# Expert matrices of a mixture-of-experts trunk fetched by GpSimd gathers of 16 KB rows instead of plain SyncE transfers

## The chip, the core and the metric

The kernel runs on one core of a Trainium2 chip. The metric is the device time of one execution in microseconds (us). Engines are named as the profile names them: PE is TensorE, PEld its weight load, ACT ScalarE, DVE VectorE, POOL GpSimd, SP SyncE.

## The reference, cut to what matters

Two decoder layers over 512 tokens of width 1024. Each has a token mixer (latent attention, differential attention, a state-space scan, one output projection) and then a mixture of experts; a final norm follows. The change is in the experts:

```python
eid = g_sel * MOE_EXPERTS_PER_GROUP + e_top        # 2 of 32 experts for each token
# tokens are sorted by expert into blocks of 128 rows; expert e owns the block
def expert_block(args):
    xblk, e = args
    return (jax.nn.silu(xblk @ w_gate[e]) * (xblk @ w_up[e])) @ w_down[e]
```

Each expert has a gate and an up matrix of 1024 x 512 and a down matrix of 512 x 1024, float32, 2 MB each. Which experts get more than one block is known only once the routers have run. Each of the 32 has a first block, and blocks 32 and on hold what does not fit.

## The kernel before, in words

Blocks are worked off in pairs. A pair takes six matrices, numbered m = 0 to 5: gate and up of its first block, gate and up of its second, down of the first, down of the second. Each has a buffer of 16 KB in each partition: slots 0 and 1 are `RING`, slots 2 to 5 are `OV`, and matrix m lies in slot (m + 2) % 6. A matrix is used in two halves, so that a pair has 12 units v = 0 to 11, two for each matrix.

For each unit ACT rounds the half into `W_H` (`high`, line 1026, `w_high`), DVE subtracts to get the rest into `W_L`, in place in the slot (`low`, line 1512, `w_low`, 128 x 2048 float32 with two inputs in SBUF), and PE makes twelve matmuls of 512 columns (`unit`, lines 2013 to 2015), which stand for a float32 product. The rows of a block are gathered by POOL into `XG`, turned by eight PE transposes (`turn_rows`, line 1998) and split by ACT and DVE (lines 1030, 1031, 1517, 1518). The hidden row block `HH` is turned by four transposes (`turn_hidden`, line 2021). DVE scales the result into `YB` (`output_half`, line 1538), and POOL scatters it to DRAM.

The order of each engine is written out by hand. PE's is in `pair`: units 0 and 1, the rows of this pair's second block, units 2 to 5, the first hidden block, units 6 to 8, the second hidden block, unit 9, the rows of the next pair's first block, units 10 and 11. ACT and DVE work some four units ahead; ACT rounds unit v once PE has done unit v - 4.

SP loads the matrices (`load_expert`, lines 614 to 619) with one plain DMA each, 2 KB runs for gate and up and 4 KB runs for down. In the loop over pairs (lines 635 to 641) it waits until PE has finished the two units of a matrix, `s_unit`, and then loads the next pair's matrix into that slot:

```python
sp.wait_ge(s_unit, i * UNITS + (2 * m + 2))
load_expert(m, e[s])
```

POOL's loop (lines 730 to 740) has, for each pair: an index copy and the gather for the first block of a later pair (`gather_next`, lines 714 to 718: copy 716, wait for the copy, DMA 698), the scatter of the pair's first block (line 722, after DVE's outputs), the scatter of its second block, the index copy and gather for the second block, and two copies of scatter indices (line 739), each once the scatter before has landed. These are four copies and four indirect DMAs.

Before the loop SP issues the first six loads: three when attention has ended (line 621), three after the normalised rows are stored (line 628). POOL then computes norms (671), clears `XG` (686), scatters the slot table (692) and gathers the first rows.

Of the kernel before, what the change touches and what calls it, by code (L numbers as in the profile page):

```python
# [22 lines left out]
P = 128  # L23
T, D, L = 512, 1024, 2
TT, KT = T // P, D // P
NH = 4
# [23 lines left out]
C_N = 1104 + 2  # L50

B_DTB, B_ALOG, B_D, B_RB, B_LAM, B_LI = 0, 16, 32, 48, 84, 340
B_N = 342
# [3 lines left out]
def shape_constants():  # L57

    c = np.zeros((P, C_N), np.float32)
    i = np.arange(P)  # L60
    c[:, C_ID:C_ID + P] = np.eye(P)
    c[:, C_U:C_U + P] = i[:, None] <= i[None, :]
    c[:, C_SU:C_SU + P] = i[:, None] < i[None, :]
    c[:, C_ONE:C_ONE + P] = 1.0
    c[:, C_CM + 384:C_CM + 512] = np.where(i[:, None] >= i[None, :], 0.0, NEG)
    c[:, C_D4:C_D4 + 4] = 4.0 - np.arange(4)
    c[:, C_D32:C_D32 + 32] = 32.0 - np.arange(32)
    c[:, C_E32:C_E32 + 32] = np.arange(32)
# [5 lines left out]
    c[::32, C_SEL] = 1.0  # L74
    pay = np.zeros((P, TT, 2, 4), np.int32)
# [6 lines left out]
    lam = np.array([[0.8 - 0.6 * math.exp(-0.3 * l), 1.0 - (0.8 - 0.6 * math.exp(-0.3 * l))] for l in range(L)], np.float32)  # L82
# [80 lines left out]
SLOT_BASE = [slot_count(max(m for m in range(NCH) if chunk_slot(m) == s)) for s in range(6)]  # L163


def hybrid_kernel(nc, x, c, positions, w_ada, b_ada, norm1_w, w_in, mla_q_norm_w, mla_w_uq, mla_kv_norm_w, mla_w_ukv,
# [4 lines left out]
    with ExitStack() as ctx:  # L171
# [39 lines left out]
        GIDX = [sb(f"gidx{s}", [P, 1], U32) for s in range(2)]  # L211
        SIDX = [sb(f"sidx{s}", [P, 4], U32) for s in range(2)]
# [83 lines left out]
        POSQ = sm(816, TT)  # L296
        ACST = F[0:TT * SH, 5376:5504]
# [12 lines left out]
        NPF = YA[0:1, 1, 3, 264:280]  # L310
        KCMP = YA[0:1, 1, 2, 256:512].rearrange("p (k e) -> p k e", k=8)
# [84 lines left out]
        s_eid = sem("s_eid")  # L396
        s_row = sem("s_row")
# [24 lines left out]
        s_sd = [kept_sem("s_sd0"), kept_sem("s_sd1")]  # L422
        s_disp = [kept_sem(f"s_disp{k}") for k in range(8)]
# [97 lines left out]
        def _(sp):  # L521
# [16 lines left out]
            with sp.Fori(0, L) as l:  # L538
# [44 lines left out]
                for at, n, w in ((B_DTB, SH, ssd_dt_bias), (B_ALOG, SH, ssd_a_log), (B_D, SH, ssd_d),  # L583
                                 (B_RB, NG, router_b_group), (B_RB + NG, NE, router_b_expert), (B_LI, 2, k_lam)):
                    small.append((BC[:, at:at + n], w[bass.ds(l, 1)].partition_broadcast(P)))
# [28 lines left out]
                def load_expert(m, e):  # L614

                    slot, kind = (m + 2) % 6, (0, 1, 0, 1, 2, 2)[m]
                    w = (exp_w_gate, exp_w_up, exp_w_down)[kind][bass.ds(l, 1), bass.ds(e, 1)]
                    sp.dma_start(SLOT[slot].rearrange("p (k n) -> p k n", k=4 if kind == 2 else KT),
                                 w.rearrange("a b (k p) n -> p (a b k) n", p=P)).then_inc(s_load[slot], 16)

                sp.wait_ge(s_ya, 2 * NH)
                for m in range(3):
                    load_expert(m, (0, 0, 1)[m])
# [4 lines left out]
                for m in (4, 5, 3):  # L628
                    load_expert(m, (0, 1, 1)[(4, 5, 3).index(m)])
# [36 lines left out]
        def _(pool):  # L666
            pool.wait_ge(s_con, 80)
            half = CON[:, C_HALF:C_HALF + 1]

            def rstd(dst, src, n, done):  # L670
                pool.tensor_tensor(dst, src, half.broadcast_to([P, n]), ALU.pow).then_inc(done, 1)  # L671
# [3 lines left out]
            with pool.Fori(0, L) as l:  # L675
                for cc in range(TT):
                    pool.wait_ge(s_msg, cc + 1)
                    rstd(RSG[:, cc, :], MSG[:, cc, :], SG, s_rsg)
                for t in range(TT):
                    pool.wait_ge(s_ms, t + 1)  # L680
                    rstd(RS[:, t:t + 1], MS[:, t:t + 1], 1, s_rs)

# [42 lines left out]
                for s in range(2):  # L725
                    pool.wait_ge(s_xt, s + 1)
                    pool.tensor_copy(GIDX[s][:, :], TBL[:, 2 + s, 0:1].bitcast(U32)).then_inc(s_pch, 1)
                    pool.wait_ge(s_pch, 5 + s)
                    gather(s)
                with pool.Fori(0, more) as i:  # L730
# [27 lines left out]
        def _(act):  # L758
# [11 lines left out]
            with act.Fori(0, L) as l:  # L770
# [248 lines left out]
                def high(i, v):  # L1019

                    slot, half, kind = unit_matrix(v % UNITS)
                    if half == 0:
                        act.wait_ge(s_load[slot], i * 16 + (SLOT_BASE[slot] + 16 * (1 + v // UNITS)))
# [52 lines left out]
        def _(dve):  # L1076
# [33 lines left out]
            with dve.Fori(0, L) as l:  # L1110
# [62 lines left out]
                signal(dve.tensor_reduce(LT, LPR.rearrange("p (k d) -> p k d", k=2), AX, ALU.add), s_lam)  # L1173

# [322 lines left out]
                link(dve.tensor_scalar(EID[0:1, 32:40], NPF[:, 0:8], float(NE - 1), None, ALU.min))  # L1497
# [4 lines left out]
                signal(dve.tensor_copy(EID[0:1, 41:42], NPF[:, 8:9]), s_eid)  # L1502

# [86 lines left out]
        def _(pe):  # L1590
# [5 lines left out]
            with pe.Fori(0, L) as l:  # L1596
# [394 lines left out]

                more = more_pairs(pe)

                def turn_rows(i, s):
                    pe.wait_ge(s_gd[s], i * 16 + 16)
                    for q in range(2):
                        for k in range(4):
                            ins = pe.transpose(tile_of(PS[q], k), tile_of(XG[s], 4 * q + k), ID)  # L1998
                    ins.then_inc(s_xt, 1)

# [80 lines left out]
```

## Time and profile before

| | |
|---|---|
| median of 3 runs | 2675.36 us (2667.46 to 2675.39) |
| the profiled execution's own time | 2671.17 us |
| its span in the profile | 2669.2 us |
| PE busy | 2404.8 us, 90% |
| DVE busy | 1834.3 us, 69% |
| ACT busy | 1415.8 us, 53% |
| POOL busy | 469.0 us, 18% |
| plain (hardware) DMA queue | 583.19 MB, 60.7% of 16 engines |
| software (POOL) DMA queue | 16.88 MB, 1.9% |
| mean granted clock of TensorE | 0.938 of full speed |

The shares are averages over unlike stages. The pairs of experts run in two stretches, about 685 to 1296 us and the like in the second layer. A row of the timeline has start, duration, engine, line, operation, what is written and read, a count, and in brackets the idle time before it with what ended it. A row of the windows view has a stretch's busy time for each engine with its count of instructions, the granted clock, the share of the DMA engines and their rate.

### The profile page before, as it was taken

How to read it: one execution, taken by the hardware profiler on the slowest of the kernel's cores; microseconds unless marked ns; L12 is line 12 of the kernel's file. 1: busy time of each engine (PE TensorE's matmuls, PEld its weight loads, DVE VectorE, ACT ScalarE, POOL GpSimd, SP SyncE). 2: the span in 40 equal slices, each digit the busy share in tenths (PEclk: the TensorE clock that was granted, in tenths of full speed). 3: DMA queues.
4: the chain of work that ended last, by engine and by line, in shares of the span. 5: the costliest groups of instructions: out<-in, count | busy, mean ns of one | idle time of the engine just before them, and what ended most of it. 6: DMA issues, size and time to landing. Idle time of an engine off the chain costs nothing.

```text
span 2669.2 us, 31271 instructions
## 1 busy us (share of the span) xinstructions
PE 2404.8 (90%) x10821; PEld 1803.5 (68%) x10821; DVE 1834.3 (69%) x1837; ACT 1415.8 (53%) x1583; POOL 469.0 (18%) x331
## 2 busy tenths in 40 slices
PE   5999988896699999999489998898849999999994
PEld 3885543385588888888368754445738888888883
DVE  4633465435699999999566245553449999999995
ACT  3322234422588888887333222443228888888872
POOL 0000000001333333333000000000022333333331
PEclk8998998996899999999799899899959999999997
DMA  7321101743599999999433201044439999999994
GB/s 246 111 105 53 32 24 36 280 158 126 192 359 357 357 362 362 385 386 378 185 122 110 95 32 56 32 158 158 150 124 372 377 371 362 364 367 362 365 361 177
DMA packets 281348, 601.11 MB, mean 225 GB/s; under 512 B 38738, under 2 KB 44082, under 8 KB 279986
## 3 DMA queue, kind: packets, MB, share of 16 engines
q1 hardware_dynamic: 260018, 583.19, 60.7%
q0 software_dynamic: 21248, 16.88, 1.9%
q8 instruction: 46, 0.75, 0.1%
q14 instruction: 36, 0.29, 0.0%
HBM read 615.50 MB, written 43.20 MB: 247 GB/s over the span
## 4 chain that ended last, share of the span: by engine, by line
PE 83%; DVE 8%; DMA 3%; issue 2%; ACT 2%; SPq 1%; POOL 1%; DVEq 0%; POOLq 0%; ACTq 0%
PE banks L2013 14%; PE banks L2015 14%; PE banks L2014 14%; PE banks L1646 7%; PE banks L1690 3%; PE banks L1692 3%; PE banks L1691 3%; PE banks L1998 2%; PE banks L1872 2%; PE banks L1942 2%; PE banks L1944 2%; PE banks L1943 2%; PE banks L1820 1%; PE banks L1746 1%; PE banks L2021 1%
## 5 line engine op out<-in xcount | busy, mean ns | idle before, releaser
L1512 DVE TENSOR_TENSOR w_low<-ov,w_high 128x2048 fp32r<-128x2048 f32 x280 | 633.7, 2286 | 24.4 <-ACT w_high L1026 22.5
L1026 ACT ACTIVATE w_high<-ov 128x2048 fp32r<-128x2048 f32 x280 | 529.3, 1922 | 44.3 <-PE banks L2015 42.7
L2013 PE MATMUL banks<-w_high,x_high 128*128 128x512 f32 x1120 | 444.8, 397 | 5.2 <-DVE x_low L1518 5.2
L2015 PE MATMUL banks<-w_high,x_low 128*128 128x512 f32 x1120 | 438.5, 392 | 0.0
L2014 PE MATMUL banks<-w_low,x_high 128*128 128x512 f32 x1120 | 437.1, 390 | 0.0
L1512 DVE TENSOR_TENSOR w_low<-ring,w_high 128x2048 fp32r<-128x2048 f32 x140 | 320.0, 2286 | 21.7 <-ACT w_high L1026 21.7
L1026 ACT ACTIVATE w_high<-ring 128x2048 fp32r<-128x2048 f32 x140 | 265.0, 1921 | 55.7 <-PE banks L2015 55.7
L2013 PEld LDWEIGHTS banks<-w_high,x_high 128*128 128x128 f32 x1120 | 211.3, 189 | 47.5 <-issue 5.9
L2015 PEld LDWEIGHTS banks<-w_high,x_low 128*128 128x128 f32 x1120 | 210.9, 188 | 45.6
L2014 PEld LDWEIGHTS banks<-w_low,x_high 128*128 128x128 f32 x1120 | 211.5, 189 | 42.3
L671 POOL TENSOR_TENSOR small<-small,con 128x4 f32<-128x4 f32 (+1 forms) x19 | 15.6, 819 | 1274.5 <-DVEq L1122 1219.2
L2013 PE MATMUL banks<-w_high,h_high 128*128 128x512 f32 x560 | 223.9, 400 | 0.0
L2015 PE MATMUL banks<-w_high,h_low 128*128 128x512 f32 x560 | 218.6, 390 | 0.0
L2014 PE MATMUL banks<-w_low,h_high 128*128 128x512 f32 x560 | 218.4, 390 | 0.0
L716 POOL COPY gidx<-tbl 128x1 uint32 x66 | 52.8, 800 | 529.1 <-PE banks L1998 529.1
L698 POOL DMA_INDIRECT mod<-h_rows,gidx x74 | 115.7, 1564 | 66.0 <-DVE ht L1538 31.3
L1998 PE MATMUL banks<-con,mod 128*128 128x128 f32 x560 | 74.4, 277 | 52.9 <-DMA mod<-h_rows,gidx 52.9
L2015 PEld LDWEIGHTS banks<-w_high,h_low 128*128 128x128 f32 x560 | 105.1, 188 | 22.2
L2014 PEld LDWEIGHTS banks<-w_low,h_high 128*128 128x128 f32 x560 | 105.4, 188 | 19.8
L2013 PEld LDWEIGHTS banks<-w_high,h_high 128*128 128x128 f32 x560 | 105.3, 188 | 19.7
L1646 PE MATMUL banks<-ht,ring 128*128 128x512 f32 x256 | 116.9, 611 | 0.0
L1690 PE MATMUL banks<-hn_high,in_high 128*128 128x512 f32 x256 | 104.9, 410 | 12.3 <-DVE hn_low L1158 12.2
(316 smaller groups left out, 4150.0 us busy)
## 6 DMA issues: line engine op xcount, KB each, us to landing
ov<-in_exp_w_gate SPq DMA_DIRECT2D x70, 2048.0 KB, 11.7
ov<-in_exp_w_up SPq DMA_DIRECT2D x70, 2048.0 KB, 11.3
ring<-in_exp_w_down SPq DMA_DIRECT2D x70, 2048.0 KB
ring<-in_w_in SPq DMA_DIRECT2D x18, 2048.0 KB
ring<-in_w_ada SPq DMA_DIRECT2D x16, 2048.0 KB
ov<-in_w_ada SPq DMA_DIRECT2D x10, 2048.0 KB, 15.3
ring<-in_w_out SPq DMA_DIRECT2D x8, 2048.0 KB
mod<-in_b_ada SPq DMA_DIRECT2D x2, 2048.0 KB, 12.2
```

The source lines that it names most:

```text
L698: pool.indirect_dma_start(XG[s], None, h2_rows, bass.IndirectOffsetOnAxis(ap=GIDX[s][:, 0:1], axis=0), bounds_check=T - 1, oob_is_err=Fals ...
L1026: act.activation(unit_of(W_H[v % 4], v), unit_of(SLOT[slot], v, half), ACT.Copy).then_inc(s_hi, 1)
L1512: dve.tensor_tensor(unit_of(W_L[slot], v, half), unit_of(SLOT[slot], v, half), unit_of(W_H[v % 4], v).bitcast(F32), ALU.subtract).then_inc ...
L1646: ins = pe.matmul(bank[:, :], lhs[k], rhs[k], start=(k == 0), stop=(k == n - 1))
L1690: pe.matmul(out_, a_h, b_h, start=(k == 0), stop=False)
L1691: pe.matmul(out_, a_h, b_l, start=False, stop=False)
L1692: return pe.matmul(out_, a_l, b_h, start=False, stop=(k == KT - 1))
L1872: ins = pe.matmul(bank[:, :], tile_of(w[:, k, :], m), HT[:, k, :], start=(k == 0), stop=(k == KT - 1))
L1998: ins = pe.transpose(tile_of(PS[q], k), tile_of(XG[s], 4 * q + k), ID)
L2013: pe.matmul(bank[:, :], t_h[:, k, :], w_h[:, k, :], start=(first and k == 0), stop=False)
L2014: pe.matmul(bank[:, :], t_h[:, k, :], w_l[:, k, :], start=False, stop=False)
L2015: ins = pe.matmul(bank[:, :], t_l[:, k, :], w_h[:, k, :], start=False, stop=(last and k == 3))
```

## The change

SP no longer loads expert matrices. POOL does, with an indirect DMA that gathers 128 rows of 16 KB, one for each partition, from the matrix seen as (layer, expert, partition) x (the rest). Partition p thus gets rows 8p to 8p + 7 of a gate or up matrix and not rows p, 128 + p, ...; so the transposes of `XG` and `HH` take every 8th and every 4th column. The row numbers are computed by DVE: 32 first blocks early in the layer (`s_first`), the eight others after routing, for which PE spreads eight expert numbers over the partitions (`s_erow`, `s_ebc`, `s_wrow`). In POOL's loop each load is a copy of one column of row numbers, a wait for that copy and the gather. Loads 0 to 4 stand ahead of the first `gather_next`, load 5 behind the two scatters.

```diff
-                more = more_pairs(sp)
-                with sp.Fori(0, more) as i:
-                    e = [sp.value_load(EID[0:1, bass.ds(i * 2 + (2 + s), 1)], min_val=0, max_val=NE - 1) for s in range(2)]
-                    for m in range(6):
-                        s = (0, 0, 1, 1, 0, 1)[m]
-                        sp.wait_ge(s_unit, i * UNITS + (2 * m + 2))
-                        load_expert(m, e[s])
...
+                def load_expert(m, rows):
+                    slot, w = (m + 2) % 6, (gate_rows, up_rows, gate_rows, up_rows, down_rows, down_rows)[m]
+                    pool.indirect_dma_start(SLOT[slot], None, w, bass.IndirectOffsetOnAxis(ap=rows, axis=0),
+                                            bounds_check=L * NE * P - 1, oob_is_err=False).then_inc(s_wd[slot], 16)
+                pool.wait_ge(s_first, 1)
+                pool.wait_ge(s_ya, 2 * NH)
+                for m in range(3):
+                    load_expert(m, WROW[:, m // 2:m // 2 + 1])
                 for t in range(TT):
                     pool.wait_ge(s_ms, t + 1)
                     rstd(RS[:, t:t + 1], MS[:, t:t + 1], 1, s_rs)
+                pool.wait_ge(s_h2, TT)
+                for m in (4, 5, 3):
+                    load_expert(m, WROW[:, (0, 0, 1, 1, 0, 1)[m]:(0, 0, 1, 1, 0, 1)[m] + 1])
...
+                def load_next(i, m):
+                    s = (0, 0, 1, 1, 0, 1)[m]
+                    after(s_unit, i * UNITS + (2 * m + 2))
+                    pool.tensor_copy(WIDX[m][:, :], WROW[:, bass.ds(i * 2 + (2 + s), 1)]).then_inc(s_pch, 1)
+                    return s
+                def landed_index(i, k, m):
+                    after(s_pch, i * 8 + k)
+                    load_expert(m, WIDX[m][:, :])
                 with pool.Fori(0, more) as i:
+                    for m in range(5):
+                        load_next(i, m)
+                        landed_index(i, 7 + m, m)
                     after(s_xt, i * 2 + 3)
-                    gather_next(0, i * 2 + 4, i * 2 + 6)
+                    gather_next(0, i * 2 + 4, i * 8 + 11)
                     scatter(i, 0)
                     scatter(i, 1)
+                    load_next(i, 5)
+                    landed_index(i, 13, 5)
                     after(s_xt, i * 2 + 4)
-                    gather_next(1, i * 2 + 5, i * 2 + 7)
+                    gather_next(1, i * 2 + 5, i * 8 + 13)
...
-                for q in (*s_gd, *s_sd, *s_disp):
+                for q in (*s_gd, *s_sd, *s_disp, *s_wd):
...
+                link(dve.tensor_scalar(PROW, CON[:, C_PART:C_PART + 1], BC[:, B_LI + 2:B_LI + 3], None, ALU.add))
+                signal(dve.tensor_scalar(WROW[:, 0:32], CON[:, C_E32:C_E32 + 32], float(P), PROW, ALU.mult, ALU.add), s_first)
...
+                dve.wait_ge(s_ebc, 1)
+                dve.tensor_scalar(WROW[:, 32:40], PS[7][:, 192:200], float(P), PROW, ALU.mult, ALU.add).then_inc(s_wrow, 1)
...
-                            ins = pe.transpose(tile_of(PS[q], k), tile_of(XG[s], 4 * q + k), ID)
+                            ins = pe.transpose(tile_of(PS[q], k), every_nth(XG[s], KT, 4 * q + k), ID)
...
-                        ins = pe.transpose(tile_of(PS[4], k), tile_of(HH, k), ID)
+                        ins = pe.transpose(tile_of(PS[4], k), every_nth(HH, 4, k), ID)
```

## Rows read from the trace of the kernel before

**Rows 1.** Page, part 1: busy us, share of the span, instructions.
```profile
PE 2404.8 (90%) x10821; PEld 1803.5 (68%) x10821; DVE 1834.3 (69%) x1837; ACT 1415.8 (53%) x1583; POOL 469.0 (18%) x331
```

**Rows 2.** Windows: one pair of experts, and a stretch of the output projection.
```profile
757.14:792.57 35.43, 35.43 (x169) 29.48 (x169) 34.09 (x25) 29.18 (x23) 12.11 (x9) 1.00 1.02 363
...
541.00:553.00 12.00, 12.00 (x55) 9.93 (x54) 2.29 (x1) 1.92 (x1) 0.00 (x0) 1.00 0.01 1
```

**Rows 3.** Waits, 757 to 1253 us: us in total, times, longest.
```profile
POOL gidx L716 <- PE banks L1998: 219.8, 14, 15.8
...
ACT w_high L1026 <- PE banks L2015: 34.7, 54, 0.8
```

**Rows 4.** Timeline of SP's DMA issues, one pair.
```profile
1004.03 6.70 SPq L618 DMA_DIRECT2D ring<-in_exp_w_down  x2
1016.02 0.38 SPq L618 DMA_DIRECT2D ov<-in_exp_w_gate  x1
```

**Rows 5.** Timeline of ACT: first use of what SP issued at 1016.02.
```profile
1037.20 1.91 ACT L1026 ACTIVATE w_high<-ov 128x2048 fp32r<-128x2048 f32 x1
```

**Rows 6.** Chain that ended last, 514 to 523 us: one 2 MB load alone.
```profile
514.49 8.05 DMA ring<-in_w_out
```

**Rows 7.** Timeline of POOL, one pair.
```profile
1005.13 0.19 POOL L716 COPY gidx<-tbl 128x1 uint32 x1 [15.76 <-PE banks L1998]
1006.30 2.20 POOL L698 DMA_INDIRECT mod<-h_rows,gidx  x1 [0.98 <-DVE ht L1538]
1008.80 3.08 POOL L722 DMA_INDIRECT expert_rows<-ht,sidx  x1 [0.30 <-issue]
1015.28 2.17 POOL L722 DMA_INDIRECT expert_rows<-mod,sidx  x1 [3.39 <-DVE mod L1538]
1017.43 1.41 POOL L716 COPY gidx<-tbl 128x1 uint32 x1
1019.72 1.06 POOL L698 DMA_INDIRECT mod<-h_rows,gidx  x1 [0.88 <-DMA expert_rows<-ht,sidx]
1020.78 1.80 POOL L739 COPY sidx<-tbl 128x3 uint32 x1
1024.78 0.19 POOL L739 COPY sidx<-tbl 128x3 uint32 x1 [2.20 <-DMA expert_rows<-mod,sidx]
```

**Rows 8.** Timeline of DVE in the same pair.
```profile
1014.31 4.49 DVE L1512 TENSOR_TENSOR w_low<-ov,w_high 128x2048 fp32r<-128x2048 f32 x2
...
1020.25 4.50 DVE L1512 TENSOR_TENSOR w_low<-ov,w_high 128x2048 fp32r<-128x2048 f32 x2 [0.26 <-ACT w_high L1026]
...
1025.32 2.28 DVE L1512 TENSOR_TENSOR w_low<-ov,w_high 128x2048 fp32r<-128x2048 f32 x1
1027.52 2.29 DVE L1512 TENSOR_TENSOR w_low<-ring,w_high 128x2048 fp32r<-128x2048 f32 x1
...
1030.98 2.29 DVE L1512 TENSOR_TENSOR w_low<-ring,w_high 128x2048 fp32r<-128x2048 f32 x1 [0.57 <-ACT w_high L1026]
```

**Rows 9.** Timeline of POOL before the first pair: scatters of 16-byte rows.
```profile
664.18 0.99 POOL L692 DMA_INDIRECT slot_table<-pay,row_idx  x1 [0.30 <-issue]
...
668.57 1.90 POOL L692 DMA_INDIRECT slot_table<-pay,row_idx  x1 [0.30 <-issue]
```

**Rows 10.** Source line 716: count, duration ns min/median/max.
```profile
L716 POOL COPY gidx<-tbl x66: 183/798/1417, 721.7 to 2601.8; 128x1 uint32 x66
```

**Rows 11.** Transposes: weight loads of line 1998, eight in a row, the longest weight loads.
```profile
L1998 PEld LDWEIGHTS banks<-con,mod x560: 138/140/230, 684.8 to 2600.6; 128*128 128x128 f32 x187
...
1015.61 1.04 PE L1998 MATMUL banks<-con,mod 128*128 128x128 f32 x8
...
L1981 PEld LDWEIGHTS banks<-ya,con 128*128 128x128 f32 x24 | 5.8, 333 | 0.0
```

**Rows 12.** Timeline before the first pair: what idles where the small steps are added.
```profile
651.05 1.87 POOL L686 MEMSET mod<- 128x1024 f32 x2 [17.99 <-DVEq L1122]
...
687.92 0.69 DVE L1517 TENSOR_TENSOR x_low<-banks,x_high 128x512 fp32r<-128x512 f32 x1 [13.90 <-ACT x_high L1031]
```

More of the change, by code:

```diff
@@ L49 @@
 C_D4, C_D32, C_E32, C_K8, C_INV, C_PH, C_HALF, C_SEL = 1024, 1028, 1060, 1092, 1100, 1101, 1102, 1103
-C_N = 1104 + 2
+C_PART = 1104
+C_N = 1106
 B_DTB, B_ALOG, B_D, B_RB, B_LAM, B_LI = 0, 16, 32, 48, 84, 340
-B_N = 342
+B_N = 343
 R_CW, R_CB, R_QN, R_KN, R_SUB, R_NW1, R_BADA, R_N = 0, 64, 80, 82, 83, 84, 92, 108
@@ L74, in shape_constants @@
     c[::32, C_SEL] = 1.0
+    c[:, C_PART] = i
     pay = np.zeros((P, TT, 2, 4), np.int32)
@@ L81, in shape_constants @@
     table[:, :, 0:2] = 1 << 20
-    lam = np.array([[0.8 - 0.6 * math.exp(-0.3 * l), 1.0 - (0.8 - 0.6 * math.exp(-0.3 * l))] for l in range(L)], np.float32)
+    lam = np.array([[0.8 - 0.6 * math.exp(-0.3 * l), 1.0 - (0.8 - 0.6 * math.exp(-0.3 * l)), l * NE * P] for l in range(L)], np.float32)
     eids = (np.arange(48, dtype=np.int32) % NE)[None, :]
@@ L160, in unit_matrix @@
     return (v // 2 + 2) % 6, v % 2, ("in", "out")[v >= 8]
-SLOT_BASE = [slot_count(max(m for m in range(NCH) if chunk_slot(m) == s)) for s in range(6)]
 def hybrid_kernel(nc, x, c, positions, w_ada, b_ada, norm1_w, w_in, mla_q_norm_w, mla_w_uq, mla_kv_norm_w, mla_w_ukv,
@@ L211, in hybrid_kernel @@
         GIDX = [sb(f"gidx{s}", [P, 1], U32) for s in range(2)]
+        WROW = sb("weight_rows", [P, 40], U32)
+        WIDX = [sb(f"widx{m}", [P, 1], U32) for m in range(6)]
         SIDX = [sb(f"sidx{s}", [P, 4], U32) for s in range(2)]
@@ L296, in hybrid_kernel @@
         POSQ = sm(816, TT)
+        PROW = sm(820, 1)
         ACST = F[0:TT * SH, 5376:5504]
@@ L310, in hybrid_kernel @@
         NPF = YA[0:1, 1, 3, 264:280]
+        EROW = YA[0:1, 1, 3, 280:320]
         KCMP = YA[0:1, 1, 2, 256:512].rearrange("p (k e) -> p k e", k=8)
@@ L396, in hybrid_kernel @@
         s_eid = sem("s_eid")
+        s_erow = sem("s_erow")
+        s_ebc = sem("s_ebc")
+        s_wrow = sem("s_wrow")
+        s_first = sem("s_first")
         s_row = sem("s_row")
@@ L422, in hybrid_kernel @@
         s_sd = [kept_sem("s_sd0"), kept_sem("s_sd1")]
+        s_wd = [kept_sem(f"s_wd{j}") for j in range(6)]
         s_disp = [kept_sem(f"s_disp{k}") for k in range(8)]
@@ L583, in _ @@
                 for at, n, w in ((B_DTB, SH, ssd_dt_bias), (B_ALOG, SH, ssd_a_log), (B_D, SH, ssd_d),
-                                 (B_RB, NG, router_b_group), (B_RB + NG, NE, router_b_expert), (B_LI, 2, k_lam)):
+                                 (B_RB, NG, router_b_group), (B_RB + NG, NE, router_b_expert), (B_LI, 3, k_lam)):
                     small.append((BC[:, at:at + n], w[bass.ds(l, 1)].partition_broadcast(P)))
@@ L612, in _ @@
                         load_bias(2, 6)
[L614 to L623, printed above, removed]
                 for t in range(TT):
@@ L627, in _ @@
                     sp.wait_ge(s_h2st, 16 * (t + 1))
-                for m in (4, 5, 3):
-                    load_expert(m, (0, 1, 1)[(4, 5, 3).index(m)])
                 for q in s_disp:
@@ L668, in _ @@
             half = CON[:, C_HALF:C_HALF + 1]
+            gate_rows, up_rows, down_rows = (w.rearrange("l e (p k) n -> (l e p) (k n)", p=P) for w in (exp_w_gate, exp_w_up, exp_w_down))
             def rstd(dst, src, n, done):
@@ L1022, in high @@
                     if half == 0:
-                        act.wait_ge(s_load[slot], i * 16 + (SLOT_BASE[slot] + 16 * (1 + v // UNITS)))
+                        act.wait_ge(s_wd[slot], i * 16 + 16 * (1 + v // UNITS))
                     if v >= 4:
@@ L1496, in _ @@
                 link(dve.tensor_reduce(NPF[:, 0:8], KCMP, AX, ALU.add))
-                link(dve.tensor_scalar(EID[0:1, 32:40], NPF[:, 0:8], float(NE - 1), None, ALU.min))
+                signal(dve.tensor_scalar(EROW[:, 0:8], NPF[:, 0:8], float(NE - 1), None, ALU.min), s_erow)
                 over = PS[2][0:1, 128:129]
@@ L1989, in _ @@
                 pe.matmul(PS[2][:, 128:129], OVR, ONE[0:NE, 0:1], **ln).then_inc(s_ov2, 1)
+                pe.wait_ge(s_erow, 1)
+                pe.matmul(PS[7][:, 192:200], ONE[0:1, :], EROW[:, 0:8], **ln).then_inc(s_ebc, 1)
                 more = more_pairs(pe)
@@ L1997, in turn_rows, with every_nth @@
                         for k in range(4):
-                            ins = pe.transpose(tile_of(PS[q], k), tile_of(XG[s], 4 * q + k), ID)
+                            ins = pe.transpose(tile_of(PS[q], k), every_nth(XG[s], KT, 4 * q + k), ID)
                     ins.then_inc(s_xt, 1)
+                def every_nth(v, n, k):
+                    return v.rearrange("p (d k) -> p k d", k=n)[:, k, :]
                 def unit(i, v):
```

1 line of the change is left out of this document (added).

## The prediction

> **What bounds the kernel now.** I read the page's busy shares first, then the windows view of single pairs, then the waits of that stretch, then the timelines of the engines that the change touches. The shares say PE 90% and POOL 18% [rows 1]; they are averages, and the change lives in the expert pairs alone. In one such pair PE is busy for all of its 35.43 us, at full granted clock, while DVE is busy for 34.09 and the DMA engines' share is 1.02 [rows 2]. So PE sets the pace, and DVE is only 1.34 us from doing so too. The waits confirm it: ACT, which takes each matrix over, waits for PE's units and is not listed as waiting for a load at all; POOL's long wait, 15.8 us in each pair, is for PE too [rows 3]. Full DMA engines cost nothing as long as the loads land before ACT wants them. They do: the load that SP issued at 1016.02 is first read at 1037.20 [rows 4, 5]. That is 21.2 us, while a 2 MB load with the engines to itself takes 8.05 us from issue to landing [rows 6].
>
> **What the removal is worth.** SP's six issues in a pair go, and six gathers of fewer and longer runs come. Even a transfer that cost nothing would gain nothing here, as no engine waits for one. I set the removal at zero; its cover is PE's 35.43 us.
>
> **What POOL gets.** Now POOL has four copies and four indirect DMAs in a pair [rows 7]. After the change it has ten of each, in one fixed order. Three things in its rows matter.
>
> First, the bare prices: a copy takes 0.19 us and an indirect DMA 1.06; between a copy and its DMA lies a gap of 0.88 to 0.98, taken as 0.93, and between two DMAs 0.30 [rows 7]. Eight index-and-gather steps (six loads, two rows gathers) cost 8 x (0.19 + 0.93 + 1.06) = 17.4 us, two scatters 2 x 1.36 = 2.7, two index copies 0.4. That is 20.5 us.
>
> Second, POOL's instructions are held up by DVE. The scatter issued at 1015.28 ends at 1017.45, which is 0.88 us behind the end, at about 1016.57, of the first of two w_low in a row; the copy that follows ends at 1018.84, with the end of the second; the copy at 1020.78 ends at 1022.58, again with a w_low [rows 7, 8]. Where no w_low runs, the same copy takes 0.19 and the DMA 1.06. So a POOL instruction that reads SBUF waits for the w_low in progress. The eight rows take 12.10 us together; bare they would take 4 x 0.19 + 4 x 1.06 = 5.0; the wait is 7.1 / 8 = 0.89 us for each. Twenty instructions then wait 17.8 us. POOL's round becomes 20.5 + 17.8 = 38.3 us, against the 35.43 in which PE could do a pair. Its wait for the scatter's landing, 2.20 us now, vanishes behind load 5; its wait for DVE's last output, 3.39, vanishes as POOL gets late.
>
> Third, the order. Load 5 stands behind the second scatter, which waits for the pair's last output, and load 0 of the next round behind that. Laid on the trace: scatter ends 1017.45; load 5's copy and DMA fall where the old index copy and gather stood and end at 1020.78; the old gather's copy then ends with the w_low at 1022.5, its DMA 0.88 behind the next, at 1025.6; the two index copies end with the w_low of 1025.32 and 1027.52, at 1027.6 and 1029.8; load 0's copy follows at once, and its DMA meets the w_low of 1030.98 and ends at 1034.15 [rows 7, 8]. SP issued this load at 1016.02 [rows 4]. Landing 8.05 us later it comes at 1042.2, 5.0 behind the 1037.20 at which ACT takes it now. So already in the second round there is no slack left that could hide a POOL round longer than PE's pair, and from there on each round takes POOL's time.
>
> **The sum.** The loop has 33 rounds in the two layers (66 copies, two in a round) [rows 10]; the first round of each layer starts with POOL idle and its loads in time, so I count 31. 31 x (38.3 - 35.43) = 31 x 2.9 = 90 us. The profiled execution took 2671.17 us, 4.2 below the median of the runs; 2671 + 90 = 2761, and 1 more for the small steps below makes 2762.
>
> **The bounds of that term.** Below, POOL's waits shrink, because w_low fills a smaller part of a longer round; with a mean wait under (35.43 - 20.5) / 20 = 0.75 us POOL would keep up, and the term is 0. Above, where w_low stand back to back POOL gets through one DMA for each, 1.90 + 0.30 = 2.2 us [rows 9]; 20 x 2.2 = 44 us would be a round, 31 x 8.6 = 267 us. I take 0.89, measured on the same forms in the same loop.
>
> **A 16 KB row.** No row has POOL gathering these. A DMA over 16-byte rows takes 0.99 and one over 4 KB rows 1.06 [rows 7, 9], so I take no growth. If a row had to be cut in four, the 1.06 could become four times that: 6 x 3.2 = 19 us in a round.
>
> **Transposes with a step.** 24 weight loads in a pair read every 8th or 4th column. Packed, one takes 140 ns and eight transposes 1.04 us, so weight loads set their pace [rows 11]. No row shows a stepped one. Below: no change. Above: the longest of any float32 weight load, 333 ns, which ran at half clock [rows 11]: 24 x 0.19 = 4.6 us in a pair. I take none, the packed row being the same operation. Under the forecast PE has 2.9 us to spare in a round, which hides up to 0.12 us for each. The Trainium skill (SBUF — State Buffer, section Door 1: The DMA port swizzle) says that SBUF has lines of 16 bytes and that each access which crosses into a new line pays; with steps of 32 and 16 bytes each element would. No run here shows that. It gives no price; by it, the rival of the slow transposes below would hold.
>
> **The rest.** The issues of loads 4, 5 and 3 fall where POOL sits idle for 18 us before its clearing of XG, and DVE's new operation and its wait for PE's spread of the expert numbers fall ahead of a 13.9 us idle of DVE [rows 12]. The row numbers of the first blocks, six more resets and four more clears at a layer's end have no rows; I set all of this at 1 us. Scatters and row gathers now queue behind 2 MB gathers in one software queue, yet a row gather is wanted a whole round later.
>
> The Trainium skill (DMA: Bandwidth & Descriptors, section Rules for kernel authors) says that spreading DMAs over the issuing engines saves only issue time, since all run on the same 16 DMA engines. By that rule the change would move nothing, 2671 us: the rival of no change below. The rows on POOL speak against it here, since its issue time is what gets long.
>
> **Rivals.**
> *No change:* POOL keeps pace. For it: a bare round of 20.5 us is far below 35.43, and w_low grows thinner. Against: 0.75 against 0.89. It gives 2672.
> *Slow transposes set the pace:* POOL keeps up, but 24 stepped loads cost PE up to 4.6 us in each of 35 pairs: 2671 + 161 = 2832, half of it 2752. For it: PE has no slack [rows 2]. Against: no row shows a price.
> *Rows are cut in pieces:* POOL's round becomes 38.3 + 19 = 57 us, 31 x 22 = 670: about 3340. Against: 16 B and 4 KB rows cost the same.
> *Faster:* PE's matmuls are slowed by the DMA writes, and longer runs free them; this decides only if matmuls are slower beside full DMA engines. DVE's 34.09 us then sets the pair: 33 x 1.34 = 44 us, 2627. Against: with DMA at 0.01, 55 matmuls ran or began in 12.00 us, 0.218 to 0.226 us each; in the pair 35.43 less 24 transposes at 0.13 leaves 32.3 for 145, 0.223 each [rows 2, 11].
>
> **Chances and range.** POOL-bound 0.63, slow transposes 0.10, cut rows 0.10, no change 0.12, faster 0.05. A difference of 0.3%, 8 us, is about what a measurement of this kernel can tell from none. Slower is then 0.83, same 0.12, faster 0.05. The forecast's own range is 37 to 41 us for a round, 2720 to 2845. The range of 8 in 10 takes in no change below and some of the back-to-back pace and of the slow transposes above, and leaves out cut rows and faster: 2668 to 2870.
>
> **What would show it.** Right: a round of 37 to 41 us; POOL never idle in it; ACT's w_high or PE waiting for a DMA once in a round, for a gate matrix; POOL's DMAs at 1 to 3 us. The share of the DMA engines falls in the loop. Wrong: a round of 35.4 with POOL idle in it (no change); line 2013 to 2015 without waits and weight loads of the transposes well above 140 ns (slow transposes); indirect DMAs of 4 us where no w_low runs (cut rows); rounds under 35.4 (faster). The number falls if POOL's mean wait is not 0.89.

## The result, and the profile of the changed kernel

The changed kernel takes 2747.27 us (median of 4 runs, 2740.43 to 2748.9), the kernel before 2671.41 beside it: a ratio of 1.0276 (95% interval 1.025 to 1.0302). The profiled execution has a span of 2745.5 us, 76.3 more than before.

From the page, parts 1, 3 and 5 (part 5: line, engine, operation, busy us, mean ns | idle time before and what ended most of it); the first line answers to [rows 1]:

```profile
PE 2434.8 (89%) x10825; PEld 1826.6 (67%) x10825; DVE 1837.9 (67%) x1843; ACT 1409.2 (51%) x1583; POOL 1038.5 (38%) x739
...
q0 software_dynamic: 51488, 457.29, 41.5%
q1 hardware_dynamic: 77458, 142.77, 14.8%
...
L1048 ACT ACTIVATE w_high<-ov 128x2048 fp32r<-128x2048 f32 x280 | 526.2, 1918 | 143.9 <-DMA ov<-in_exp_w_gate,widx 109.7
```

The bytes have moved from the plain queue to POOL's, and ACT now waits 109.7 us for gate matrices, a wait that was not there before. Where PE stands is seen in single pairs. Windows of four pairs in a row (us, PE, PEld, DVE, ACT, POOL, granted clock, DMA share, GB/s), which answer to [rows 2]:

```profile
727.50:763.03 35.53, 35.53 (x170) 29.60 (x168) 32.92 (x25) 28.01 (x22) 28.45 (x19) 1.00 0.72 277
763.03:802.43 39.40, 35.99 (x170) 29.57 (x169) 34.08 (x25) 29.02 (x23) 31.46 (x22) 1.00 0.80 322
802.43:839.69 37.26, 37.26 (x169) 31.01 (x169) 35.47 (x25) 30.10 (x23) 27.66 (x21) 0.95 0.92 375
839.69:875.20 35.51, 35.51 (x170) 29.68 (x168) 33.01 (x25) 28.10 (x22) 28.39 (x19) 1.00 0.80 322
```

In the 39.40 us PE is idle for 3.4; in the 37.26 it is never idle, but 1.8 us slower at a lower clock; then a pair of the old length. Timelines of ACT, PE and POOL at the end of the first of these two:

```profile
796.86 1.92 ACT L1048 ACTIVATE w_high<-ov 128x2048 fp32r<-128x2048 f32 x1 [6.32 <-DMA ov<-in_exp_w_gate,widx]
...
802.43 0.49 PE L2045 MATMUL banks<-w_high,x_high 128*128 128x512 f32 x1 [3.41 <-DVE x_low L1544]
```

The late gate matrix holds ACT for 6.32 us, the rows of the next pair are split later behind it, and PE waits 3.41 for them. The round of POOL (one pass through its loop) that issues the loads, answering to [rows 7], with two rows of DVE among its own:

```profile
1009.77 0.18 POOL L738 COPY widx<-weight_rows 128x1 uint32 x1
1010.31 2.27 DVE L1538 TENSOR_TENSOR w_low<-ring,w_high 128x2048 fp32r<-128x2048 f32 x1
1010.83 2.64 POOL L673 DMA_INDIRECT ov<-in_exp_w_gate,widx  x1 [0.89 <-POOL widx L738]
1013.17 2.28 DVE L1538 TENSOR_TENSOR w_low<-ring,w_high 128x2048 fp32r<-128x2048 f32 x1
1013.46 2.02 POOL L738 COPY widx<-weight_rows 128x1 uint32 x1
1016.36 1.02 POOL L673 DMA_INDIRECT ov<-in_exp_w_up,widx  x1 [0.87 <-POOL widx L738]
...
1028.49 2.06 POOL L726 DMA_INDIRECT expert_rows<-ht,sidx  x1 [0.30 <-issue]
1033.94 2.19 POOL L726 DMA_INDIRECT expert_rows<-mod,sidx  x1 [3.40 <-DVE mod L1564]
```

The bare prices are those of before (0.18, a gap of 0.87 to 0.89, 1.02), and each can be stretched to 2 us or more by a w_low: the gather of 2.64 us ends 0.89 behind the end of the first w_low, the copy of 2.02 us with the end of the second. Over the 31 rounds behind the first pair of each layer (567.49 and 598.84 us, taken as PE's pairs) a round is 37.6 us, POOL busy for 28.8 of it (435.20 and 457.82 us); the rest, 8.8, is little more than the 8.0 of bare gaps in the prediction. POOL is full, but for some 0.8 us a round.

The loads themselves got no slower. From the source view of line 673:

```profile
L673 POOL DMA_INDIRECT ov<-in_exp_w_up,widx x66: 1016/1022/3128, 706.9 to 2663.1; - x66
...
DMA to landing us min/median/max: 8.9/12.0/19.0
```

A gather of 128 rows of 16 KB takes POOL the same 1.02 us as one of 4 KB rows, and lands as SP's loads did (median 11.5 us before).

**Where the 76 us are.** The 33 pairs that another pair follows took 1242.9 us (605.53 + 637.41) against 1172.7 before (16 pairs in 568.81 us, 17 in 603.9): 70.2. PE's idle time in them is 43.0 (22.8 + 20.2). PE's busy time is 27.3 longer. Of that, 33 x 0.08 = 2.6 is the length of undisturbed pairs, 35.51 for 35.43. The lower granted clock accounts for 20.8: a pair's length times what its granted clock lacks to 1, summed over the pairs, is 24.4 us, against 3.6 before. The last 3.9 lie in pairs with a stop in them or just behind one, whose PE was busy for 35.7 to 36.1 at full clock, as in the second row above. The remaining 6 us lie outside these pairs; the kernel before alone varied by 11 from run to run.

### The profile page after: what moved, and what is told of

Its sections match the earlier page's. It is cut to its first block, busy times and chain, and to the rows that moved or that the text cites. A ratio compares the mean times of both kernels' runs of the same rounds, so it can differ in the third digit from the quotient of the medians.

```text
span 2745.5 us, 31703 instructions
## 1 busy us (share of the span) xinstructions
PE 2434.8 (89%) x10825; PEld 1826.6 (67%) x10825; DVE 1837.9 (67%) x1843; ACT 1409.2 (51%) x1583; POOL 1038.5 (38%) x739
## 3 DMA queue, kind: packets, MB, share of 16 engines
q1 hardware_dynamic: 77458, 142.77, 14.8%
## 4 chain that ended last, share of the span: by engine, by line
PE 55%; issue 11%; DMA 11%; DVE 10%; POOL 8%; ACT 3%; SPq 1%; POOLq 1%; DVEq 0%; ACTq 0%
PE banks L1672 7%; PE banks L2045 6%; PE banks L2047 6%; PE banks L2046 6%; DMA ov<-in_exp_w_gate,widx 5%; PE banks L1716 3%; PE banks L1718 3%; PE banks L1717 3%; DMA expert_rows<-mod,sidx 2%; PE banks L1898 2%; PE banks L1968 2%; PE banks L1970 2%; PE banks L1969 2%; POOL sidx L761 2%; POOL widx L738 2%
## 5 line engine op out<-in xcount | busy, mean ns | idle before, releaser
L1048 ACT ACTIVATE w_high<-ov 128x2048 fp32r<-128x2048 f32 x280 | 526.2, 1918 | 143.9 <-DMA ov<-in_exp_w_gate,widx 109.7
L2045 PE MATMUL banks<-w_high,x_high 128*128 128x512 f32 x1120 | 454.6, 406 | 48.1 <-DVE x_low L1544 48.0
L2047 PE MATMUL banks<-w_high,x_low 128*128 128x512 f32 x1120 | 446.1, 398 | 0.0
L2046 PE MATMUL banks<-w_low,x_high 128*128 128x512 f32 x1120 | 445.8, 398 | 0.0
L1538 DVE TENSOR_TENSOR w_low<-ring,w_high 128x2048 fp32r<-128x2048 f32 x140 | 319.9, 2285 | 16.3 <-ACT w_high L1048 16.2
L702 POOL DMA_INDIRECT mod<-h_rows,gidx x74 | 160.6, 2171 | 68.0 <-POOL gidx L720 41.3
L738 POOL COPY widx<-weight_rows 128x1 uint32 x198 | 172.6, 872 | 13.7 <-PE banks L2047 12.7
L673 POOL DMA_INDIRECT ov<-in_exp_w_gate,widx x66 | 127.0, 1925 | 58.2 <-POOL widx L738 41.5
L673 POOL DMA_INDIRECT ov<-in_exp_w_gate,weight_rows x4 | 6.1, 1517 | 360.4 <-issue 180.9
L673 POOL DMA_INDIRECT ov<-in_exp_w_up,widx x66 | 110.6, 1676 | 57.8 <-POOL widx L738 40.2
L673 POOL DMA_INDIRECT ring<-in_exp_w_down,widx x66 | 108.5, 1645 | 59.2 <-POOL widx L738 52.8
L2045 PEld LDWEIGHTS banks<-w_high,h_high 128*128 128x128 f32 x560 | 105.8, 189 | 22.8 <-issue 3.2
L2047 PEld LDWEIGHTS banks<-w_high,h_low 128*128 128x128 f32 x560 | 105.1, 188 | 22.8
```

The source lines that it names most:

```text
L673: pool.indirect_dma_start(SLOT[slot], None, w, bass.IndirectOffsetOnAxis(ap=rows, axis=0), bounds_check=L * NE * P - 1, oob_is_err=False). ...
L702: pool.indirect_dma_start(XG[s], None, h2_rows, bass.IndirectOffsetOnAxis(ap=GIDX[s][:, 0:1], axis=0), bounds_check=T - 1, oob_is_err=Fals ...
L738: pool.tensor_copy(WIDX[m][:, :], WROW[:, bass.ds(i * 2 + (2 + s), 1)]).then_inc(s_pch, 1)
L1048: act.activation(unit_of(W_H[v % 4], v), unit_of(SLOT[slot], v, half), ACT.Copy).then_inc(s_hi, 1)
L1538: dve.tensor_tensor(unit_of(W_L[slot], v, half), unit_of(SLOT[slot], v, half), unit_of(W_H[v % 4], v).bitcast(F32), ALU.subtract).then_inc ...
L2045: pe.matmul(bank[:, :], t_h[:, k, :], w_h[:, k, :], start=(first and k == 0), stop=False)
```

## The experiments

Theory: POOL's round of 20 instructions in order, stretched by DVE's w_low, is longer than PE's pair, and nothing else in the change costs. Rivals: the gathers cost by their landing or their queue; the transposes with a step cost; the order on POOL costs, not its length. All medians are of 4 runs or more, ratios to the kernel before with 95% intervals.

**Fewer index copies** (two copies of two columns in a round for six of one):

```diff
-                    pool.tensor_copy(WIDX[m][:, :], WROW[:, bass.ds(i * 2 + (2 + s), 1)]).then_inc(s_pch, 1)
+                    pool.tensor_copy(WIDX[g][:, :], WROW[:, bass.ds(i * 2 + 2, 2)]).then_inc(s_pch, 1)
```

> The changed kernel, but with two index copies of two columns in a round instead of six of one column; the six gathers keep their order. Theory (POOL's round is too long, 20 instructions that each wait for a w_low): a round loses four copies with their gaps and waits, about 4 x (0.19 + 0.6 + 0.8) = 6 us of 37.4, falls under PE's 35.4, and the time comes back to 2675 to 2690. Rival order (load 0 and load 5 stand behind the second scatter, whatever POOL's work is): load 5 is still issued behind the scatter and load 0 only some 3 us earlier, so most of the loss stays, 2715 to 2740. Rival slow transposes, and rival slower landing of gathers: no change, 2747.

**Each w_low as two instructions**, so that POOL can get in between the halves:

```diff
-                    dve.tensor_tensor(unit_of(W_L[slot], v, half), unit_of(SLOT[slot], v, half),
-                                      unit_of(W_H[v % 4], v).bitcast(F32), ALU.subtract).then_inc(s_lo, 1)
+                    for k in range(2):
+                        part = slice(2 * k, 2 * k + 2)
+                        ins = dve.tensor_tensor(unit_of(W_L[slot], v, half)[:, part, :], unit_of(SLOT[slot], v, half)[:, part, :],
+                                                unit_of(W_H[v % 4], v).bitcast(F32)[:, part, :], ALU.subtract)
+                    ins.then_inc(s_lo, 1)
```

> The changed kernel with each w_low of 128x2048 made as two instructions of 128x1024 one behind the other; POOL's work and order stay. Theory (POOL waits for the w_low in progress): the wait for one is halved, some 20 x 0.4 = 8 us come off POOL's round, which falls under PE's pace: 2675 to 2700, the upper end if DVE, 12 x 0.08 us busier in a pair, becomes the bound. If POOL's time is its own and the waits for w_low are not what fills it: 2747 or more. Rival order: some gain, as the steps behind the scatter get shorter, 2700 to 2730. Rivals slow transposes and slower landing: 2747 or more.

The first gave 2689.63 us (1.0066, 1.005 to 1.0081), the second 2689.38 (1.0059, 1.0043 to 1.0074): either one alone (a relief of POOL, below) gives back some 58 of the 76 us; what is left lies mostly in late pairs from the 12th on. One undisturbed pair of each, windows view, fewer copies and then split w_low:

```profile
758.48:793.98 35.50, 35.50 (x169) 29.77 (x168) 34.10 (x25) 29.14 (x22) 23.35 (x17) 1.00 0.89 358
```

```profile
761.93:797.43 35.50, 35.50 (x169) 29.77 (x168) 34.83 (x37) 29.15 (x22) 17.75 (x21) 1.00 0.89 358
```

With split w_low POOL does the same 20 instructions in 17.75 us for 28.8; their bare time is 8 x (0.19 + 1.06) + 2 x 1.06 + 2 x 0.19 = 12.5, so the mean wait fell from 0.81 to 0.26. The Trainium skill (SBUF — State Buffer, section SBUF: two separate sides) has the rule: VectorE and GpSimd share a pair of SBUF ports as an exclusive lock held for the whole instruction, among others by a VectorE operation with two SBUF inputs against a GpSimd one that reads SBUF, and DMAs issued from SP are free of it. These runs agree on the wait, 0.26 us with the instruction halved for 0.81; that SP's DMAs are free of it, no run here tests.

**The control: w_low split in the kernel before**, the same edit.

> The kernel before with each w_low as two instructions of 128 x 1024, nothing else; SP still loads. Theory: PE's 35.43 us bounds the pair and DVE grows from 34.09 to about 34.8, so no change: 2670 to 2678 us. Rival 1 (the split itself makes a pair faster, so that its gain in the changed kernel says nothing of POOL): below 2660 us. Rival 2 (DVE becomes the bound): above 2685 us.

2672.27 us (1.0, 0.9989 to 1.001). The split in itself gives nothing; what it gave above went through POOL. But it did not shorten POOL's waits here. POOL's busy time in a pair rose from 12.1 us [rows 2] to 16.3, a mean wait of 1.41 us for its eight instructions in place of 0.89. Windows of one pair of this kernel, then DVE and POOL in it:

```profile
796.56:831.98 35.42, 35.42 (x169) 29.47 (x168) 34.79 (x37) 29.14 (x22) 16.29 (x8) 1.00 1.02 362
```

```profile
800.98 4.62 DVE L1514 TENSOR_TENSOR w_low<-ov,w_high 128x1024 fp32r<-128x1024 f32 x4
801.94 4.51 POOL L722 DMA_INDIRECT expert_rows<-mod,sidx  x1 [6.74 <-DVE mod L1541]
```

The scatter comes 0.96 us behind the start of four halves in a row and is through only behind the last of them. So it went for 32 of the 33 such scatters in this trace. In the changed kernel with the split, 29 of 33 came as late, to within a hundredth or two of a microsecond, and were through in 1.12 us, behind the first half. No run shows what decides. That the split brought relief there is in part luck.

**The kernel before with SP's loads as 16 KB rows and the transposes with a step**, the change without POOL:

```diff
-                    sp.dma_start(SLOT[slot].rearrange("p (k n) -> p k n", k=4 if kind == 2 else KT),
-                                 w.rearrange("a b (k p) n -> p (a b k) n", p=P)).then_inc(s_load[slot], 16)
+                    sp.dma_start(SLOT[slot], w.rearrange("a b (p k) n -> (a b p) (k n)", p=P)).then_inc(s_load[slot], 16)
```

> The kernel before with one part of the change alone: SP loads the matrices as 16 KB rows, with plain DMAs at its old places, and the transposes take every 8th and every 4th column. Theory (POOL's round): the pair stays at 35.4 to 35.5 us and the time is that of before within 0.3%, 2668 to 2680; the share of the DMA engines in a pair falls from 1.02. Rival slow transposes: over 2700. If longer runs free PE's matmuls: under 2660.

2674.58 us over 11 runs (1.0006, 0.9997 to 1.0015). The step and the longer rows together are worth 0.08 us a pair in the windows (35.51 for 35.43), and nothing that the times can tell from none, though the weight loads did get slower. Source view of the transposes of XG in this kernel, against 138/140/230 in [rows 11]:

```profile
L1997 PEld LDWEIGHTS banks<-con,mod x560: 185/188/231, 685.8 to 2605.8; 128*128 128x128 f32 x187
```

**Load 5 ahead of the two scatters:**

```diff
-                    scatter(i, 0)
-                    scatter(i, 1)
                     load_next(i, 5)
                     landed_index(i, 13, 5)
+                    scatter(i, 0)
+                    scatter(i, 1)
```

> The changed kernel with load 5 moved ahead of the two scatters; POOL's instructions are the same in number. Theory (length of POOL's round): little change, 2735 to 2750, since only the few waits of POOL for DVE's last output are filled. Rival order: the wait for the second scatter no longer holds load 5, and most of the loss goes, 2680 to 2700. Rivals slow transposes and slower landing: 2747.

2794.92 us (1.0458, 1.0442 to 1.0474): slower than the change, which neither the theory nor a rival had. Waits between 757 and 1253 us (us in total, times, longest), and POOL's timeline at such a wait:

```profile
POOL sidx L761 <- DMA expert_rows<-ht,sidx: 48.7, 10, 7.2
```

```profile
1048.97 1.00 POOL L726 DMA_INDIRECT expert_rows<-mod,sidx  x1 [0.30 <-issue]
1049.95 0.21 POOL L720 COPY gidx<-tbl 128x1 uint32 x1
1051.04 2.35 POOL L702 DMA_INDIRECT mod<-h_rows,gidx  x1 [0.88 <-POOL gidx L720]
1059.16 0.81 POOL L761 COPY sidx<-tbl 128x3 uint32 x2 [5.77 <-DMA expert_rows<-ht,sidx]
```

The copies of scatter rows may be made only when the scatters have landed. With load 5 no longer between them, POOL stands there, with load 0 of the next round behind it. In the changed kernel the same wait is 2.8 us in 2 times.

**The same order without that wait** (SP waits for the landing and passes it on, the copies go behind loads 0 and 1), and **the changed kernel's own order with the same edit:**

```diff
+                with sp.Fori(0, more) as i:
+                    for s in range(2):
+                        sp.wait_ge(s_sd[s], i * 16 + 16)
+                        sp.sem_inc(s_slot[s], 1)
...
-                        after(s_sd[s], i * 16 + 16)
+                        after(s_slot[s], i + 1)
```

> The order of load 5 ahead of the two scatters, which gave 2794.9 us, but POOL no longer waits for the scatters' landing in that place: SP waits for it and passes it on, and the two copies of scatter rows stand behind loads 0 and 1 of the next round. Theory (that order lost because POOL stood up to 7.2 us in a round at the copies of scatter rows, for a landing that now came late): those 53 us in 13 rounds go, 4.1 us a round; its rounds of 39.4 become 35.5 to 36.5: 2680 to 2725 us. Rival (load 5 early is itself what hurts, as POOL waits there for PE's last unit with the scatters queued behind it): no better than the changed kernel, 2745 to 2795 us.

> The changed kernel in its own order (load 5 behind the two scatters), but SP waits for the scatters' landing and passes it on, and the two copies of scatter rows stand behind loads 0 and 1 of the next round. Theory (POOL's instructions and their waits for w_low fill the round): the changed kernel's POOL stood only 4.3 us in 13 rounds for a landing, 0.3 us a round; at most 10 us go: 2735 to 2750 us. Rival (the loop that sets the pace runs through the landing: in the changed kernel's chain between 1000 and 1110 us the scatter's DMA makes 18%): 2690 to 2725 us.

2741.81 us (1.0274, 1.0245 to 1.0303) and 2753.2 (1.032, 1.0295 to 1.0345). So the wait for the landing was what made load 5 first slower, by 53 us; without it both orders cost about what the change costs (1.0276), and neither order nor landing is its cause. The first gained less than was expected of it (2680 to 2725); the second came out just above its 2735 to 2750. Windows over the 31 rounds of the first show where its gain went: POOL's busy time rose from 26.5 to 29.4 us a round when the wait went, and the round came to 37.5, not 35.5. It fits that, while POOL stood for a landing, w_low went by that it would else have waited for.

**Two more copies in a round** into tiles that nothing reads:

```diff
+                    if m in (1, 3):
+                        after(s_pch, i * 10 + (8, 11)[m // 2])
+                        pool.tensor_copy(WIDX[6 + m // 2][:, :], WROW[:, bass.ds(i * 2 + (2 + s), 1)]).then_inc(s_pch, 1)
```

> The changed kernel with two more index copies in each round on POOL (for loads 1 and 3, each waited for, into tiles that nothing reads). Theory (POOL's round sets the pace): each adds 0.19 of work, a gap of 0.9 and a mean wait for w_low of 0.8, 1.9 us, so 3.8 us a round; over 31 rounds 118 us: 2865; POOL idles in some of its rounds now, which can take up to a third of that: 2820 to 2870 us. Rival (POOL's length is hidden, and the cost comes from the gathers' queue or landing): no change, 2742 to 2752 us.

2780.46 us (1.0419, 1.0363 to 1.0474): POOL's length does count, but at less than a third of the price, which no expectation had. POOL's timeline:

```profile
1054.08 1.37 POOL L738 COPY widx<-weight_rows 128x1 uint32 x1
1055.61 0.18 POOL L741 COPY widx<-weight_rows 128x1 uint32 x1 [0.17 <-POOL widx L738]
1056.67 2.84 POOL L673 DMA_INDIRECT ov<-in_exp_w_up,widx  x1 [0.87 <-PE banks L2049]
```

The gap of 0.9 us belongs to the DMA behind a copy, not to the copy (0.17 here), and a copy right behind one that has just waited out a w_low finds none in progress. The round grew by 1.1 us (38.7 for 37.6), not by 3.8.

**Both reliefs at once:**

> Both reliefs of POOL at once: two index copies of two columns in a round instead of six (14 copies and DMAs... now 16 instructions with the rows' and scatters' own instead of 20), and each w_low as two instructions. Theory (POOL's round is what costs, and only that): with either relief alone the time was 2689.6 and 2689.4 us, with rounds of 35.5 us except for two to six late ones in a layer; with both, POOL has several us of slack in each round, so the late ones go too, and what is left over the kernel before is 0.08 us a pair of stepped transposes (35.51 against 35.43, 35 pairs: 2.6 us) and about 1 us in the first pair of each layer: 2674 to 2680 us. Rival (what is left after either relief is a price of the gathers themselves, their queue or their landing): it stays at 2686 to 2692 us.

2692.04 us (1.008, 1.0063 to 1.0097): the rival's number. But it isn't a price of each gather: all pairs take 35.5 us except, in each layer, the first, the 12th and the 13th. Windows of those two, then POOL's and DVE's timelines in an ordinary pair (first three rows) and in the 12th:

```profile
1081.30:1121.85 40.55, 35.67 (x169) 29.58 (x168) 33.80 (x36) 27.96 (x22) 25.95 (x17) 0.97 0.69 269
1121.85:1159.62 37.77, 37.77 (x168) 31.43 (x169) 36.14 (x38) 30.19 (x23) 18.08 (x16) 0.94 0.99 407
```

```profile
1050.19 4.62 DVE L1540 TENSOR_TENSOR w_low<-ov,w_high 128x1024 fp32r<-128x1024 f32 x4
1051.15 1.12 POOL L726 DMA_INDIRECT expert_rows<-mod,sidx  x1 [3.26 <-DVE mod L1567]
1052.57 2.02 POOL L673 DMA_INDIRECT ring<-in_exp_w_down,widx  x1 [0.30 <-PE banks L2029]
...
1085.69 4.62 DVE L1540 TENSOR_TENSOR w_low<-ov,w_high 128x1024 fp32r<-128x1024 f32 x4
1086.76 4.41 POOL L726 DMA_INDIRECT expert_rows<-mod,sidx  x1 [3.58 <-DVE mod L1567]
1091.48 5.48 POOL L673 DMA_INDIRECT ring<-in_exp_w_down,widx  x1 [0.30 <-issue]
1096.97 4.32 POOL L720 COPY gidx<-tbl 128x1 uint32 x1
1104.71 1.02 POOL L702 DMA_INDIRECT mod<-h_rows,gidx  x1 [3.42 <-issue]
```

The scatter comes 0.96 us behind the start of four halves in a row and is through in 1.12; in the 12th pair it comes 1.07 us behind and takes 4.41, to 0.86 behind the end of all four, and the next two instructions fare alike. The 0.11 us may come of a slowdown ahead of the stand told next: from the 121st indirect DMA of the layer on, the gap behind a copy is 0.97 us or more, in the rounds before and after 0.86 to 0.91 (but for one of 1.15). No run separates the two. Then POOL stands 3.42 us before a gather, waiting for nothing that the profile shows. Load 0 is issued at 1107.06 and not about 1096. Two pairs of 40.55 + 37.77 cost 7.3 us over 2 x 35.5, the two layers 14.8 (40.91 + 37.54 in the second) of the 20.

This stand of 3.4 us is in every kernel with gathers for all six loads, and behind the 127th indirect DMA of each layer. Whether the count makes it was asked in two ways, **with the down matrices back on SP** (8 indirect DMAs in a round for 10, both reliefs kept) and **with 40 small indirect DMAs more during attention:**

```diff
+                    for m in BY_SP:
+                        s = (0, 0, 1, 1, 0, 1)[m]
+                        sp.wait_ge(s_unit, i * UNITS + (2 * m + 2))
+                        load_expert(m, e[s])
```

> Both reliefs of POOL (as in the run that gave 2692.0 us), and the two down matrices of a pair loaded by SP again, as rows of 16 KB; POOL gathers the four gate and up matrices. In all traces with POOL's gathers so far POOL's sequencer stands 3.1 us once in each layer, always behind the 127th indirect DMA of that layer, and from the 120th on each takes 0.1 us longer; in the run with both reliefs that is in the 12th pair, the only late one (40.6 us, and 37.8 for the next). Theory (what was left is this one stall, tied to the count of indirect DMAs): with 8 instead of 10 indirect DMAs a round the 127th falls three rounds later, so the late pair is the 15th, not the 12th; the time stays: 2686 to 2694 us. Rival 1 (the stall is tied to the place in the layer, or to the blocks beyond the 32nd): it stays in the 12th pair. Rival 2 (it comes from gathers of 16 KB rows lying in one queue with POOL's other DMAs, and fewer of them end it): no late pair, 2673 to 2680 us.

> Both reliefs of POOL, as in the run that gave 2692.0 us, and 40 more indirect DMAs on POOL in each layer, each of 128 rows of 16 bytes into a tile that nothing reads, issued during attention, where POOL sits idle for some 180 us. Theory (what is left over the kernel before comes from POOL's stand behind a number of indirect DMAs, not from a place in the layer): the stand of 3.1 us comes 40 DMAs sooner, which is four rounds of ten; the late pair, the 12th of each layer before, becomes the 7th to the 9th, and the time stays: 2686 to 2696 us. Rival 1 (it belongs to a place in the layer or to the blocks of that pair): the 12th pair stays the late one. Rival 2 (only DMAs that move 16 KB or 4 KB rows count for it): the 11th or 12th pair.

The 40 more gave 2692.33 us (1.0086, 1.0065 to 1.0106), with the 12th pair late as before (41.0 us) and the stand behind the 167th: the 40 don't count, against the theory. With the down matrices on SP the stand came two pairs later, not three (2.28 us of idle time), behind the 125th. In all these kernels 109 indirect DMAs of the loop lie ahead of it; a place in the layer is excluded, and what is counted stays open, as does whether the 12th pair would be in time without it.

The run with the down matrices on SP was no clean test otherwise. It took 2764 to 2818 us in four runs, too far apart for a ratio, and all four slower than both reliefs with no load on SP (2692.04). POOL's timeline in the run of 2807 us, and the landing of its scatters between 757 and 1253 us:

```profile
771.72 1.06 POOL L728 DMA_INDIRECT mod<-h_rows,gidx  x1 [0.88 <-POOL gidx L746]
781.26 1.33 POOL L786 COPY sidx<-tbl 128x3 uint32 x2 [8.48 <-DMA expert_rows<-mod,sidx]
782.52 1.20 POOL L763 COPY widx<-weight_rows 128x2 uint32 x1
784.62 1.09 POOL L697 DMA_INDIRECT ov<-in_exp_w_gate,widx  x1 [0.91 <-POOL widx L763]
...
DMA to landing us min/median/max: 7.3/14.6/23.7
```

Here a scatter lands after 14.6 us, with both reliefs and all loads on POOL after 3.5. SP's loads beside it are not all of that: with fewer copies alone, and all loads on POOL, it was 9.0. POOL stands for the landing with the next gate matrix queued behind, as with load 5 first.

**Only the gate matrices gathered** (SP loads the four others, no relief):

> The changed kernel without either relief, but POOL gathers only the two gate matrices of a pair; SP loads the up and down matrices as plain 16 KB rows. POOL has 8 instructions of loads and their copies fewer in a round (12 for 20) and 108 to 116 indirect DMAs in a layer, under 127. Theory (POOL's round and the stall behind the 127th indirect DMA are the whole cost): no late pair at all, 35.5 us each, and the two gathers left cost nothing: 2673 to 2680 us. Rival (a gather itself costs, by its landing or by what it does to the queue, whatever POOL's length): a third of the loss stays, 2690 to 2705 us.

2685.18 us (1.0062, 1.0034 to 1.0089): between the two expectations. There is no stand of 3.4 us, and all but five of 33 pairs take at most 36.1 us. A pair of 44.8 us and the next of 37.3 make 11 of the 13 us, by one late gate matrix in the first layer, ahead of whose gather POOL had spent 4.38 us on a scatter and 3.23 waiting for one to land:

```profile
1193.28 1.91 ACT L1075 ACTIVATE w_high<-ov 128x2048 fp32r<-128x2048 f32 x1 [12.05 <-DMA ov<-in_exp_w_gate,widx]
```

None of the runs beats the kernel before. PE's 35.43 us bound it, and no edit here touches them.

## Why the prediction was right, and where its steps were off

**What bounds the kernel, and the removal at zero:** right. SP's loads as long rows gave 2674.58 us, no gain; the share of the DMA engines fell to 0.72 to 0.92 in the pairs above, and freed nothing. That ends the rival "faster".

**The bare prices and the 16 KB row:** right (1.02 us; no cut rows).

**The wait of 0.89 us for each POOL instruction:** 0.81 measured, a round of 37.6 against 38.3. The mechanism is the forecast one: POOL's instructions wait for w_low, and with halves the wait fell to 0.26 and most of the loss went. But the wait isn't a constant for each POOL instruction, as that step had it. It hangs on when POOL asks: one more copy added half a microsecond, not 1.9, and halves in the kernel before raised the wait to 1.41. That 0.81 came so near 0.89 is in part luck.

**The order, "no slack left":** right in that a gate matrix is late from the third pair on (ACT waits 6.32 us). "POOL never idle" was too strict: its wait for DVE's last output comes back in a round that follows a late one (3.40 us at 1033.94). The forecast that the wait for the scatter's landing vanishes behind load 5 is what load 5 first confirmed from the other side.

**The sum:** 31 x 2.9 = 90 was 31 x 2.2 = 68 in the rounds. Of the pairs' 70.2 us PE stood idle for 43.0; 20.8 is time lost at 1.2 GHz after its stops, which the sum did not have as a term. As POOL was full all the while, I take it to have set the round with or without that; how long PE would have stood at full clock isn't shown. **The rest at 1 us** was 6.

**Transposes at nothing:** 0.08 us a pair. The 16-byte line rule of the Trainium skill (SBUF — State Buffer, section Door 1: The DMA port swizzle) fits the direction, 188 for 140 ns a weight load. Nearly all of that stays hidden behind PE's matmuls: the rival of the slow transposes falls, by the run that has the step without POOL.

**No change:** it fell in the kernel as changed, but by little. With 16 POOL instructions or with split w_low, POOL keeps up in nearly all rounds. The rule on the issuing engine (the Trainium skill, DMA: Bandwidth & Descriptors, section Rules for kernel authors) is borne out for the transfers, which land as before (12.0 for 11.5 us), and not for the time (2.8% more).

## What to carry to other kernels

Before moving loads to GpSimd, add up its round in order, copies, gaps and waits for VectorE's two-input operations included, and compare it with the pace of the bound engine: a mean busy share of 38% hid a round that was 2 us too long. If it is too long, cut instructions first; halving the VectorE operations that hold it up helped here, but raised POOL's waits in the kernel before, so look at the trace. An order that put a wait for a landing ahead of the next load cost some 50 us more here. A wait that one engine makes only to pass on can go to an idle one, but freed time may be taken up by another wait.

## What the runs showed that was not expected

**PE's clock after a short stop.** Windows of the changed kernel around PE's idle 3.4 us; the third column from the end is the granted clock, 1.00 being 2.4 GHz:

```profile
796.00:803.60 7.60, 4.19 (x19) 3.17 (x18) 4.79 (x4) 6.56 (x6) 4.99 (x5) 1.00 1.02 435
803.70:807.10 3.40, 3.40 (x10) 2.62 (x9) 3.40 (x3) 2.22 (x2) 3.10 (x2) 0.50 1.02 439
807.10:812.00 4.90, 4.90 (x27) 4.16 (x26) 4.90 (x4) 4.86 (x5) 4.31 (x3) 1.00 1.01 435
```

The clock is still full during the stop, falls to 1.2 GHz 1.3 us after PE has resumed at 802.43, and is back 3.4 us later.

**Back-to-back halves can keep POOL out** for all four of them: 4.41 us where 0.11 us earlier was 1.12, and 4.51 in nearly every pair of the control. **POOL's stand of 3.4 us** after 109 indirect DMAs of the loop has no cause in the profile.
